# One modulation order, joined latent norm and rotation, four-block gathers and leaner gated norms in a two-layer diffusion block

**Trace summary.** How to read it: one execution, slowest core, us unless ns; L and a number is a source line. 1 busy time by engine, 2 the same in 40 slices (tenths; PEclk the granted TensorE clock), 3 DMA queues, 4 the chain that set the end, 5 groups by cost and what they waited for, 6 DMA issues and landing times.

```text
span 2658.0 us, 38654 instructions
## 1 busy us (share of the span) xinstructions
PE 2268.3 (85%) x16293; PEld 1210.4 (46%) x16293; DVE 852.1 (32%) x2094; ACT 436.5 (16%) x947; POOL 272.9 (10%) x321
## 2 busy tenths in 40 slices
PE   4789999788888499999999499999568679888896
PEld 2346555677767133323223257558456422222221
DVE  1035334477643312222121303300664512122223
ACT  1214112222221000000000203303432100000000
POOL 0000000133200511100110140000100030000000
PEclk9889999888899699999999699999778789999997
DMA  7100354300042399999999542211004479999995
GB/s 272 57 32 1 128 213 109 101 3 3 5 180 102 114 398 384 376 374 394 373 371 371 177 79 67 44 49 48 33 3 151 182 288 409 409 410 410 409 410 207
DMA packets 187848, 541.20 MB, mean 204 GB/s; under 512 B 36720, under 2 KB 71984, under 8 KB 181296
## 3 DMA queue, kind: packets, MB, share of 16 engines
q1 hardware_dynamic: 171680, 494.05, 48.8%
q0 software_dynamic: 7392, 24.12, 4.0%
q10 hardware_dynamic: 8624, 20.80, 2.2%
HBM read 520.57 MB, written 19.40 MB: 203 GB/s over the span
## 4 chain that ended last, share of the span: by engine, by line
PE 44%; SPq 7%; DMA 6%; DVE 4%; issue 3%; ACT 3%; POOL 0%; ACTq 0%; DVEq 0%; POOLq 0%
PE bank L481 7%; SPq L2629 6%; DMA arena<-in_moe_w_up_dram 4%; PE bank L2774 4%; PE bank L2807 4%; PE bank L2788 4%; PE bank L512 4%; PE bank L2783 4%; PE bank L2844 2%; PE bank L2815 2%; PE bank L2358 2%; PE bank L2731 2%; PE bank L2756 1%; PE bank L2716 1%; DVE arena L2158 1%
## 5 line engine op out<-in xcount | busy, mean ns | idle before, releaser
L481 PE MATMUL bank<-arena,ring 128*128 128x384 f32 (+1 forms) x704 | 246.6, 513 | 11.4 <-DVEq L3209 8.6
L481 PEld LDWEIGHTS bank<-arena,ring 128*128 128x128 f32 x704 | 135.3, 193 | 121.7 <-issue 34.6
L3021 DVE TENSOR_TENSOR arena<-arena,bank 128x512 f32<-128x512 f32 x32 | 21.9, 686 | 426.5 <-PE bank L2792 302.4
L2358 PE MATMUL bank<-ring,arena 128*128 128x256 f32 x640 | 143.5, 387 | 1.1 <-DVEq L3209 1.1
L2844 PE MATMUL bank<-arena 128*64 128x512 f32 x512 | 127.7, 608 | 7.1 <-ACT arena L2920 6.5
L2358 PEld LDWEIGHTS bank<-ring,arena 128*128 128x128 f32 x640 | 124.1, 195 | 19.2 <-DVEq L3209 1.7
L461 DVE COPY arena<-bank 128x384 f32<-128x384 f32 (+2 forms) x48 | 25.3, 527 | 329.6 <-PE bank L481 203.6
L2913 ACT ACTIVATE arena<-bank 128x512 f32<-128x512 f32 x32 | 19.1, 597 | 669.8 <-PE bank L2744 402.6
L856 PE MATMUL bank<-arena,ring 128*128 128x384 f32 x384 | 127.1, 489 | 0.6 <-DVEq L3209 0.6
L512 PE MATMUL bank<-ring,arena 128*128 128x256 f32 x512 | 110.8, 379 | 0.0
L2979 DVE TENSOR_TENSOR X<-X,bank 128x512 f32<-128x512 f32 x64 | 44.0, 687 | 191.7 <-PE bank L2731 191.7
(11 more groups left out here) (402 smaller groups left out, 3432.0 us busy)
## 6 DMA issues: line engine op xcount, KB each, us to landing
ring<-in_moe_w_gate_dram SPq DMA_DIRECT2D x91, 1024.0 KB, 16.2
ring<-in_moe_w_up_dram SPq DMA_DIRECT2D x91, 1024.0 KB, 14.8
arena<-in_moe_w_down_dram SPq DMA_DIRECT2D x85, 1024.0 KB, 18.3
ring<-in_w_mod_dram SPq DMA_DIRECT2D x48, 1024.0 KB, 7.0
ring<-in_moe_w_down_dram SPq DMA_DIRECT2D x43, 1024.0 KB, 10.9
arena<-in_moe_w_gate_dram SPq DMA_DIRECT2D x37, 1024.0 KB, 15.9
arena<-in_moe_w_up_dram SPq DMA_DIRECT2D x37, 1024.0 KB, 14.6
ring<-in_odd_w_in_dram SPq DMA_DIRECT2D x16, 1024.0 KB, 5.6
```

The lines of the kernel that those rows point to most:

```text
L481: mm = nc.tensor.matmul(bk[:, 0:b_ - a], lhs(k), rhs(k, a, b_), start=k == 0, stop=k == kb - 1)
L2358: mm = nc.tensor.matmul(bank[n % 4][:, 0:CW], mix(k, tl), slot(idxs[j])[:, k, :], start=k == 0, stop=k == KB - 1)
```

**Old kernel.**

- median time, three runs: 2652.77 us
- profiled execution: time, span: 2659.83 us, 2658.0 us
- busy: PE / VectorE / ScalarE: 85% / 32% / 16%
- 0 to 55 us (both start phases): PE busy, DMA share, GB/s: 18.41 us, 0.96, 328
- 107 to 132 us (latent norm): PE busy, granted clock: 7.84 us, 0.74
- 729 to 759 us (`gated_norm0`): PE, VectorE busy, DMA share: 21.86 us, 16.13 us, 0.89
- 2011 to 2030 us (`gated_norm1`): PE, VectorE busy, DMA share: 13.69 us, 11.16 us, 0.95
- 890 to 1470 us (expert loop of layer 0): PE busy, DMA share, GB/s: 561.73 us, 0.95, 357
- 2110 to 2658 us (expert loop of layer 1): PE busy, DMA share, GB/s: 457.59 us, 0.91, 361

**Computes.**

```python
for layer in range(DEPTH):                                   # DEPTH = 2
    m_lat = split((silu(c) @ w_mod[layer] + b_mod[layer]), 6)      # third 0 = parts 0, 1; third 1 = 2, 3; third 2 = 4, 5
    m_ctx = split((silu(c_ctx) @ w_mod[layer] + b_mod[layer]), 6)
    u_lat, u_ctx = x * (1 + m_lat[1]) + m_lat[0], ctx * (1 + m_ctx[1]) + m_ctx[0]
    o_lat, o_ctx = even_mixer(u_lat, u_ctx, ...) if layer % 2 == 0 else odd_mixer(u_lat, u_ctx, ...)
    x = layer_norm(ALPHA * x + m_lat[2] * o_lat)
    y = expert_choice_ffn(x * (1 + m_lat[4]) + m_lat[3], ...)
    x = layer_norm(ALPHA * x + m_lat[5] * y)                 # layer 0 does the same for ctx
# even mixer: p = u @ w_in; latents p[3], p[4] of width 256 -> rms * gain -> @ w_uq, @ w_ukv (q, k, v of MLA)
#             the rope parts of q and k are rotated; attention; gated delta scan; both joined -> @ w_out
# odd mixer:  neighbourhood attention; gated linear scan (hgrn); both joined -> @ w_out
def gated_rms(o, gain, z):      # after either scan, per head of 128
    return rms(o) * gain * silu(z)
def expert_choice_ffn(h, ...):  # per expert: xe = h[idx]; (silu(xe @ w_gate) * (xe @ w_up)) @ w_down * gate, added back
    ...
```

**Change tried.** The start gives ScalarE only three small loads ahead of the silu, loads the tokens after it, and moves all other small loads into the latents' phase; token transposes and modulation are joined to the same phase. The latent norm moves into the phases of the latents and of the projections from them, with the logarithms ahead of the exponentials; the rotation becomes three jobs among the projections. The gated norms square in halves, take a square root and a reciprocal, multiply by the row factor and the gate in one VectorE instruction per head, and apply the gain in the copy out of the transposes. Their modulation thirds move to the last tile of the first scan and to the head of the second. Gathered rows are turned four blocks at a time.

```diff
@@ start
+            def turn_latent(k):
+                for i in range(LT):
+                    mm = nc.tensor.transpose(bank[k % 4][:, i * P:(i + 1) * P], X[:, CT + i, k * P:(k + 1) * P], ident)
+                mm.then_inc(tr_full_l, 1)
...
             def pe():
                 nc.tensor.wait_ge(silu_c, 1)
-                mod.pe_rows(range(KB))
+                mod.pe_rows(range(KB - 1))
+                nc.tensor.wait_ge(loaded, early_loads)
+                for k in range(EARLY):
+                    turn_latent(k)
+                    turn_context(k)
+                mod.pe_rows(range(KB - 1, KB))
                 mod.pe_turn()
+                nc.tensor.wait_ge(mod_added, 1)
+                for k in range(EARLY, KB):
...
             def act():
...
+                nc.scalar.wait_ge(first_loaded, 48)
+                nc.scalar.wait_ge(pad_zero, 1)
+                nc.scalar.activation(CPAD[:, :, 0:2], CC, ACT.Silu).then_inc(silu_c, 1)
                 load(X[:, 0:CT, :], t["ctx"].rearrange("o (t p) d -> p (o t) d", p=P))
                 load(X[:, CT:NT, :], t["x"].rearrange("o (t p) d -> p (o t) d", p=P))
-                load(COLS[:, 0:2], t["q_gain_cols"])
...
-                nc.scalar.wait_ge(first_loaded, 48)
-                nc.scalar.activation(CPAD[:, :, 0:2], CC, ACT.Silu).then_inc(silu_c, 1)
                 mod.act()
-                nc.scalar.wait_ge(loaded, n_load[0])
-                nc.scalar.activation(ALOG, ALOG, ACT.Exp)
...
+                for k in range(KB):
+                    nc.scalar.wait_ge(tr_full_l, k + 1)
+                    nc.scalar.activation(UT[:, k, S_CTX:TOK], bank[k % 4][:, :], ACT.Identity,
+                                         bias=MC[:, 0, k, 0:1], scale=MC[:, 0, KB + k, 0:1]).then_inc(tr_done_l, 1)
@@ mla_latents (its loads are the ones taken from start)
+                wait_chunk(nc.tensor, i_r)
+                nc.tensor.wait_ge(pj_act, ba + 1)
+                rotary(0, *ALL[0])
+                nc.tensor.wait_ge(consts_loaded, 16)
+                nc.tensor.wait_ge(pj_act, ba + n // 2)
+                nc.tensor.wait_ge(pj_dve, bd + n // 2)
+                square_sums(0)
+                square_sums(1)
+                rotary(1, *ALL[1])
...
+                out(0)
+                out(2)
+                square(0)
+                out(4)
+                out(6)
+                square(1)
                 nc.scalar.wait_ge(consts_loaded, 16)
                 for g in range(2):
...
+                        ac(nc.scalar.activation(RN[:, g, a:b_], bank[2 * g + 2 + i][:, 0:b_ - a], ACT.Ln,
+                                                bias=C("eps"), scale=1.0 / (2 * P)))
+                ac.settle()
                 for g in range(2):
+                    nc.scalar.activation(RN[:, g, :], RN[:, g, :], ACT.Exp, scale=-0.5).then_inc(ms_rs, 1)
...
+        def normed_latents(g):
+            if not g:
+                nc.vector.wait_ge(loaded, total_loads_at_start + 16)
+            nc.vector.wait_ge(ms_rs, g + 1)
+            for k in range(2):
+                v = P34[:, 2 * g + k, :]
+                nc.vector.scalar_tensor_tensor(v, v, (GQ, GKV)[g][:, k:k + 1], RN[:, g, :], ALU.mult, ALU.mult).then_inc(ms_out, 1)
@@ mla_up
+            def rotation(x, tmp):
+                def products(bk):
+                    return nc.tensor.matmul(bk[:, :], R_SWAP, x, start=True, stop=True)
+                def rotated(eng, bk):
+                    dv(eng.tensor_tensor(tmp, bk[:, :], R_SIN, ALU.mult))
+                    dv.then(eng.tensor_tensor(x, x, R_COS, ALU.mult))
+                    return eng.tensor_tensor(x, x, tmp, ALU.add)
+                return (ik, products, rotated)
+            for m, (i, x) in enumerate(((n_q + 1, KR[:, S_CTX:TOK]), (n_q + 5, QR[:, 0, S_CTX:TOK]), (n_q + 9, QR[:, 1, S_CTX:TOK]))):
+                jobs.insert(i, rotation(x, TMP[m]))
@@ gdn_scan
+            mod = Modulation(1, 1, (3, 7), 1024)
...
+                        if l == 3 and n == NT - 1:
+                            nc.tensor.wait_ge(gd["attn"], 2 * n + 2)
+                            mod.pe_rows(range(0, 3))
+                        if l == 4 and n == NT - 1:
+                            mod.pe_rows(range(3, 5))
...
+                    else:
+                        mod.pe_rows(range(5, KB))
@@ gated_norm
-                nc.scalar.activation(SQ, O, ACT.Square).then_inc(gt_sq, 1)
+                for s in halves:
+                    nc.scalar.activation(SQ[:, s, :], O[:, s, :], ACT.Square).then_inc(gt_sq, 1)
...
-                ac.then(nc.scalar.activation(R, R, ACT.Ln, bias=C("eps"), scale=1.0 / P))
-                nc.scalar.activation(R, R, ACT.Exp, scale=-0.5).then_inc(gt_rs, 1)
+                nc.scalar.activation(R, R, ACT.Sqrt, bias=C("eps"), scale=1.0 / P).then_inc(gt_rs, 1)
...
+                dv.then(nc.vector.reciprocal(R, R))
                 for i in range(nt):
-                    o = heads(O[:, i, :])
-                    dv.then(nc.vector.tensor_tensor(o, o, over_cols(R3[:, i, :]), ALU.mult))
-                    dv.then(nc.vector.tensor_tensor(o, o, over_heads(GN[:, l, :]), ALU.mult))
-                    nc.vector.tensor_tensor(O[:, i, :], O[:, i, :], Z[:, i, :], ALU.mult).then_inc(gt_ready, 1)
-                if mod:
-                    mod.dve()
+                    for h in range(H):
+                        o = O[:, i, h * P:(h + 1) * P]
+                        ins = nc.vector.scalar_tensor_tensor(o, o, R3[:, i, h:h + 1], Z[:, i, h * P:(h + 1) * P], ALU.mult, ALU.mult)
+                    ins.then_inc(gt_ready, 1)
...
-                if mod:
-                    mod.pe_rows(range(KB))
...
-                if mod:
-                    mod.pe_turn()
@@ hgrn_scan
+            mod = Modulation(1, 2, (1, 2), next(HG_FREE))
...
+                mod.pe_rows(range(KB))
                 for n in range(NT):
...
             def act():
+                mod.act()
                 nc.scalar.activation(SG, SG, ACT.Silu)
...
-                nc.vector.wait_ge(hg["zero"], HG_0 + 1)
...
                         if n:
+                            mod.dve()
+                            nc.vector.wait_ge(hg["zero"], HG_0 + 1)
@@ expert_loop
-                def gather(i, k):
-                    nc.tensor.wait_ge(ex["xe"], at("xe", i, k + 1))
...
-                    mm = nc.tensor.transpose(GA_[:, 0:2 * CAP_L], XGL[:, k * P:(k + 1) * P], ident)
+                def gather(i, g):
+                    nc.tensor.wait_ge(ex["xe"], at("xe", i, 4 * g + 1))
...
+                    for k in range(4 * g, 4 * g + 4):
+                        mm = nc.tensor.transpose(gathered_lat(k), XGL[:, k * P:(k + 1) * P], ident)
                     if with_ctx:
+                        if g == 0 and i:
+                            nc.tensor.wait_ge(ex["ht"], at("ht", i - 1, 2 + 1))
...
-                                if gathers:
-                                    gather(i + 1, f)
+                                if gathers and f % 4 == 0:
+                                    gather(i + 1, f // 4)
@@ turn, context part
+                        if gathers:
+                            nc.tensor.wait_ge(ex["xe"], at("xe", i + 1, KB + 1))
@@ the list of phases
-        start(Modulation(0, 0, (0, 1), 0))
-        modulated_transpose(0, 1, 0)
+        start(Modulation(0, 0, (3, 7), 27600))
         mla_latents()
-        mla_norm()
         mla_up()
-        mla_rope()
         mla_attention()
```

More of the change, by code:

```diff
@@ L281, in act @@
[L281 to L288, removed]
@@ L311, in dve @@
-                dv.then(nc.vector.tensor_tensor(LB, LB, LB, ALU.subtract))
-                dv.then(nc.vector.tensor_scalar(OML, LB, -1.0, 1.0, ALU.mult, ALU.add))
                 mod.dve()
+                for k in range(KB):
+                    nc.vector.wait_ge(tr_full_c, k + 1)
+                    nc.vector.tensor_scalar(UT[:, k, 0:S_CTX], bank[4 + k % 4][:, 0:S_CTX],
+                                            MC[:, 0, KB + k, 1:2], MC[:, 0, k, 1:2], ALU.mult, ALU.add).then_inc(tr_done_c, 1)
@@ L376, in program, with project @@
         tr_full_l, tr_full_c, tr_done_l, tr_done_c = (sem(f"tr_{x}") for x in ("full_l", "full_c", "done_l", "done_c"))
[L378 to L415, removed]
         pj_full, pj_act, pj_dve = sem("pj_full"), sem("pj_act"), sem("pj_dve")
-        def project(name, jobs, pool=None, act_after=None):
+        def project(name, jobs, pool=None, act_after=None, before={}):
             b = base("pj", len(jobs))
@@ L529, in program @@
         R_COS, R_SIN, R_SWAP = ROPE_T[:, 0:512], ROPE_T[:, 512:1024], ROPE_T[:, 1024:1152]
+        bias_in, bias_made, banded = [sem(f"bias_in{i}") for i in range(2)], sem("bias_made"), sem("banded")
+        ms_sq, ms_sum, ms_rs, ms_out = (sem(f"ms_{x}") for x in ("sq", "sum", "rs", "out"))
+        lnc_loaded = sem("lnc_loaded")
+        LNR = A(28560, P)[0:4 * KB * DEPTH, :]
+        RN = A(14592, 2, TOK)
         def mla_latents():
```

(141 more changed lines are left out.)

139 lines of the change are left out of this document (62 added, 77 removed).

**Outcome.** Change in run time: -2.7%.

| | before | after |
|---|---|---|
| median time | 2653.66 us (2652.3 to 2655.28, 4 runs) | 2583.35 us (2581.2 to 2585.43, 4 runs) |
| ratio to before | | 0.9732, 95% interval 0.972 to 0.9744 |
| profiled execution: time, span | 2659.83 us, 2658.0 us | 2584.7 us, 2582.9 us |
| PE / VectorE / ScalarE busy | 85% / 32% / 16% | 86% / 32% / 16% |

The change saves 70.3 us by the medians. The profiled execution of before was about 6 us longer than its median, so the two traces differ by 75.1 us.

A forecast was written before the change was run, and what follows sets the result against it. Waits were taken to bind more than work where the change acts: data, phase boundaries, chains between ScalarE and VectorE. Savings of 13 + 16 + 6 + 16 - 4 + 9 = 56 us gave 2596 us, range 2576 to 2618 us.

The forecast's parts named there:

- the front: Start, latent norm and rotation: waits for data and phase boundaries bind there; savings of 13, 16 and 6 us.
- The gathers: Gathers by four remove most of 11.2 us of waits in layer 0, 9 us saved; layer 1 gains nothing.
- the start: Start of the kernel: early silu, rows run as weights land, latents at about 42 instead of 55.2 us; 13 us saved.
- the latent norm: From the latents' start to the projections' start: 58 to 62 us instead of 76.4 us; 16 us saved.
- the rotation: The rotation's phase of 8.6 us leaves about 2.6 us of products; 6 us saved.
- The leaner norms and the moved thirds: Gated norms save 16 us; thirds moved into scans return about 4 us at the first's end, nothing at the second's head.
- The way in which it would have been slower: Both scans and each turn: TensorE stalls on late modulation weights and folded rows, about 70 us, ending at 2667 us; slower 0.02.

**Why the prediction held, and where it was out.**

The forecast was 2596 us, a saving of 56 us; the time was 2583.35 us, a saving of 70.3 us. The direction was right, and the front was right in mechanism and size. The gathers were taken too small by about 20 us and the gated norms with their thirds too large by 5 us or more, so the sum owes part of its closeness to errors that point opposite ways.

The main causes of the measured outcome are two. **The joined front** (start, latent norm, rotation) saves about 35 us: with the old front put back alone the kernel took 2617.83 us, 34.5 us more. **The gathers by four blocks** save about 29 us: with one block at a time put back alone it took 2612.19 us, 28.8 us more. The two together are 63.3 of the 70.3 us.

- *The front, forecast at 13 + 16 + 6 = 35 us, by term.* By the traces it was 10.7 for the start, 18.1 for the latent norm and 8.2 for the rotation, 37.0 us together; against the run with the old front put back, the start's part was 7.9 us. The method, products that stay plus what is left of each wait, worked. In the start, the data came when the forecast said: it had put the rows and the tokens at about 33 us, and TensorE, which had stood 6.15 us for the tokens, began to turn them at 32.56 us. What was sized too small is the work behind them: copy, turn and modulation were to take 9 us, up to 42 us, and took 12.0 us, up to 44.56 us.
- *The gathers, forecast at 9 us in layer 0 and nothing in layer 1.* This is the step that failed, by its size and by its mechanism. The forecast took the 11.2 us that TensorE waited for the fold as all there was to gain. By the traces the stretch from layer 0's first gather to layer 1's projections shrank by 25.6 us, and layer 1's expert part by 5.7 us, 2.7 of them ahead of its first product and 3.0 in the loop. The wait was the small part: with one block at a time through two banks, which removes the wait, the kernel took 2606.67 us, only 5.5 us less than through one. The large part is the alternation itself. With the banks of the kernel after and no waits between the blocks, but single blocks among the products again, the kernel took 2601.37 us, 18.0 us more than by four; a satisfied wait added ahead of the blocks gave 2602.47 us, the same within the runs' scatter. A block and its four product records took 1.48 us when alternated and 1.14 us in fours, and 0.33 us times 8 blocks times 7 pairs is 18.5 us. The rest of the 28.8 us lies in layer 1 and ahead of the first pair, where layer 0's first gather also runs by four: from it to the first product went 12.2 us (894.6 to 906.8) before and 8.4 us (851.0 to 859.4) after, though by the gathers for the next pair only 1.4 us of that lead was left.
- *The leaner norms and the moved thirds, forecast at 16 - 4 = 12 us.* This term was sized too large. With the thirds gone from them, the norms shortened almost as forecast: from the norm's first work on TensorE to its output projection went 29.3 us before and 18.4 us after in the first, 18.5 and 12.0 us in the second. But the scans took back more than 4 us: 7.3 us in the first (1.5 to 8.3 us over all profiled runs with that scan), where TensorE's last tile carries rows of the modulation among its own steps, and 6.4 us in the second, where the forecast had "nothing" because TensorE has little to do there. It overlooked ScalarE, which works in order: the copy of the rows stood ahead of the silu and the gates, and they began 19.1 us into the scan instead of 12.7 us. The net is 3.7 us in these traces. With the thirds put back into the norms alone, the kernel took 2583.29 us: the move is worth nothing. Without the move the leaner norms gain little either, since TensorE then carries the modulation's rows through them: the first took 26.1 us and the second 19.3 us. What the whole term is worth by the runs is what the two main causes leave, about 7 us by the medians (70.3 less 63.3) and 2 us by the ratios (71.1 less 68.7). In it are 3.6 us of another part of the change, a wait of VectorE for GpSimd's zeroed states that was moved behind the second scan's first products. Neither the norms nor that wait was run alone.
- *The way in which it would have been slower*, TensorE stalling on late modulation weights in both scans and on folded rows in each turn of the expert loop, about 70 us: the scans did lose, but 14 us together, and TensorE stood for weights only at the head of the second (3.36 and 0.67 us); for folded rows the gathers stood once in each layer, for 2.5 and 1.5 us, ahead of its first product and not in the loop.

Why the alternation costs 0.33 us a block is shown only in part. The timelines show that the shape of TensorE's tiles changes with each kind: 128\*128 and 64\*128 for the transposes, 128\*64 for the products. In the run with single blocks and no waits, products that follow others of the same shape, with other weights and another bank, lost nothing (eight records in 1.72 us), while four between two changes of shape took 1.01 us, 0.15 us more than at that pace. The Trainium skill, "TensorEngine Tiling (Array Packing)", section Key Properties, says that a change of tiling mode drains the engine. The trace agrees with that as far as it goes: by fours these changes fall to a quarter, and 0.33 us a block goes. No run here changed the shapes alone, so a drain and other costs that come with a change of shape are not told apart.

The Trainium skill, "Perfetto Trace Analysis", section Identifying the Most-Contended Engine, warns that the busy share of matmuls is a poor measure of how near a kernel is to its limit. The trace agrees: 71.14 of 72 us were busy in a window of the loop before, with 424 records, and after the change as many fitted into 69 us.

**What to carry to other kernels.**

When TensorE is busy for nearly all of a loop, compare the step from one record to the next in the alternated stretch with the step where the same records stand in a row: a stream broken up by single transposes loses time that is counted as busy and that no list of waits shows. When work is moved into an "idle" stretch, check every engine that it passes through in order, not only the one that has room; a copy queued ahead of the work that the stretch waits for can cost as much as the move saves (here 2583.29 us without it, 2583.35 us with it). And when a wait is shortened, size the work that stays behind it as well: after the tokens had landed, the start still took 12.0 us.

**What was unexpected of the hardware.**

Waits that are already satisfied cost nothing measurable on TensorE: 42 of them more, 2602.47 against 2601.37 us with ranges that overlap. Apart from the one step in a turn that waited (0.78 us), a gathered block's transposes and four product records take 1.47 us whether the blocks go through one bank, through two or with no wait at all, and 1.14 us in groups of four. The start, too, was bound by small loads for longer than their early issue suggested: the silu's three small loads, issued by 2.1 us, held it until 11.63 us (8.14 us of idle time put down to the last of them), while the stream of `w_mod` had been issued at 0.73 us.
